# Chunk decays of a state-space mixer: from products on TensorE to a broadcast by DMA, a mask on GpSimd and exponentials head by head

## The diff under test

The running sums of all chunks are brought into rows of heads by a product with a triangle matrix (16 rows now, 80 before), copied by ScalarE into SBUF and stored to a buffer in DRAM. For each group and chunk a DMA broadcasts eight heads' rows (4 KB) over all 128 partitions into one of three buffers. GpSimd puts -1e9 where the causal mask is zero. ScalarE takes the exponential head by head, eight instructions of 128 elements, with a bias per partition that holds log(dt) minus the running sum; so dt is within the exponential, and GpSimd's product of x with dt goes. The segment products and the constants for them go from TensorE, GpSimd and VectorE. PSUM banks that come free let the chunk's output use two banks and its transposes a bank of their own; the transposes of the chunk before now stand behind the state and the off-diagonal product in TensorE's order.

```diff
+    cs_d = nc.dram_tensor("cs_rows", [16, 16, 128], F32, kind="Internal").ap()
...
+        csb = [carve(M_C1 + o * KB, [128, 8, 128], F32) for o in (4, 12, 16)]
...
-        CGRP = [list(range(c0, min(17, c0 + 4))) for c0 in range(0, 17, 4)]
-        NDT = 13 + 5 * len(CGRP)
+        CGRP = [list(range(c0, c0 + 4)) for c0 in range(1, 17, 4)]
+        NDT = 11
...
+            sp.wait_ge(s_cst, 4)
+            sp.dma_start(out=cs_d.rearrange("c h l -> h c l"), in_=csT).then_inc(s_csd, 16)
+            sp.wait_ge(s_csd, 16)
+            for q in range(1, 33):
...
+                g, c = (q - 1) // 16, (q - 1) % 16 + 1
+                if q >= 4:
+                    sp.wait_ge(s_es, 2 * (q - 3))
+                sp.dma_start(out=csb[q % 3], in_=cs_d[c - 1:c, g * 8:(g + 1) * 8, :].partition_broadcast(128)).then_inc(s_csb[q % 3], 16)
...
-            def x_dt(g, c):
-                n, h0, q = tn(c), g * 8, g * 16 + c
-                pool.wait_ge(s_xb, xb_done(g, c))
-                if q >= 3:
-                    pool.wait_ge(s_ymm, q - 2)
-                pool.tensor_tensor(out=h8(xdt_sb[c % 2][:n]), in0=h8(xs_all[:n, c, :]),
-                                   in1=sm["dt"][:n, c, h0:h0 + 8].unsqueeze(2).to_broadcast([n, 8, 64]), op=ALU.mult).then_inc(s_xdt, 1)
+            def cs_mask(g, c):
+                q = g * 16 + c
+                pool.wait_ge(s_csb[q % 3], 16 * ((q + 2) // 3))
+                pool.affine_select(out=csb[q % 3], in_=csb[q % 3], pattern=[[0, 8], [1, 128]], compare_op=ALU.is_ge, fill=-1.0e9, base=0,
+                                   channel_multiplier=-1).then_inc(s_sel, 1)
...
                     gated(g, k)
                     if k + 2 <= 16:
-                        x_dt(g, k + 2)
+                        cs_mask(g, k + 2)
...
-            def segments(g, c, hb):
-                q, h0 = g * 16 + c, g * 8 + hb * 4
-                bk = PSG + hb
-                if q >= 2:
-                    pe.wait_ge(s_es, 2 * (q - 2) + hb + 1)
-                pe.matmul(P[bk][:, :], lhsT=ncsT2[:, c, :], rhs=sel2[:, h0:h0 + 4, :].rearrange("p a b -> p (a b)"), start=True, stop=False)
-                pe.matmul(P[bk][:, :], lhsT=ident_bf[:, :], rhs=mneg4[:, :], start=False, stop=False)
-                for hh in range(4):
-                    mm = pe.matmul(P[bk][:, hh * 128:(hh + 1) * 128], lhsT=sel2[:, h0 + hh, :], rhs=csT2[:, c, :], start=False, stop=hh == 3)
-                mm.then_inc(s_seg, 1)
...
             def y_diag(g, c):
                 q, h0 = g * 16 + c, g * 8
-                pe.wait_ge(s_xdt, q)
-                if q >= 2:
-                    pe.wait_ge(s_t1b, q - 1)
-                if c == 1 and g == 1:
-                    pe.wait_ge(s_yT, q - 1)
-                elif q >= 3:
-                    pe.wait_ge(s_yT, q - 2)
+                bk = PY + q % 2
+                if q >= 3:
+                    pe.wait_ge(s_t1b, q - 2)
...
             def gn_transposes(g, c):
                 q = g * 16 + c
                 pe.wait_ge(s_gn, q)
-
-                pe.wait_ge(s_t1b, q + 1 if c < 16 else q)
-                if c == 16:
+                if q >= 2:
                     pe.wait_ge(s_yT, q - 1)
...
                         y_diag(g, k)
-                    if k + 1 <= 16:
-                        segments(g, k + 1, 0)
                     for m in lists[0]:
                         fill(m)
-                    if k + 1 <= 16:
-                        segments(g, k + 1, 1)
-                    if k >= 2:
-                        gn_transposes(g, k - 1)
                     if k + 1 <= 16:
                         if k + 1 <= 15:
                             states(g, k + 1)
                         y_off(g, k + 1)
+                    if k >= 2:
+                        gn_transposes(g, k - 1)
                     for m in lists[1]:
                         fill(m)
...
-            for q, cl in enumerate(CGRP):
-                c0, nn = cl[0], len(cl)
-                srcp = P[7][:80, 0:nn * 128].rearrange("p (a b) -> p a b", a=nn)
-                dve.wait_ge(s_dtc_act, 7 + 3 * q)
-                dve.tensor_tensor(out=r1[:, 0:nn, :], in0=srcp, in1=hiA[:, 0:nn, :], op=ALU.subtract).then_inc(s_dtc_dve, 1)
...
+            dve.tensor_tensor(out=ldc[:, :, :], in0=sm["ex"], in1=sm["cs"], op=ALU.subtract).then_inc(s_dtc_dve, 1)
...
+            act.activation(out=sm["ex"], in_=sm["ax"], func=AF.Ln).then_inc(s_dtc_act, 1)
...
             def decays(g, c, hb):
                 q = g * 16 + c
-                act.wait_ge(s_seg, 2 * (q - 1) + hb + 1)
+                act.wait_ge(s_sel, q)
                 if q >= 2:
                     act.wait_ge(s_m, 2 * (q - 2) + hb + 1)
-                act.activation(out=es_sb[hb], in_=P[3 + hb][:, :], func=AF.Exp).then_inc(s_es, 1)
+                for hh in range(4):
+                    h = g * 8 + hb * 4 + hh
+                    es = act.activation(out=es_sb[hb][:, hh * 128:(hh + 1) * 128], in_=csb[q % 3][:, hb * 4 + hh, :], func=AF.Exp,
+                                        bias=ldc[:, c, h:h + 1])
+                es.then_inc(s_es, 1)
```

More of the change, by code:

```diff
@@ L89, in build @@
         tri_f = sb("tri_f", [128, 128], F32)
-        mneg4 = sb("mneg4", [128, 512], BF16)
+        ldc = sb("ldc", [128, 17, 16], F32)
         stat = sb("stat", [128, 7, 17], F32)
@@ L109, in build @@
         w_z = [carve(M_LW, [128, 8, 512], BF16), carve(M_C2, [128, 8, 512], BF16)]
-        r1 = carve(M_LW + 8 * KB, [80, 4, 128], F32)
-        r2 = carve(M_LW + 10 * KB, [80, 4, 128], F32)
-        zero_f = carve(M_LW + 12 * KB, [128, 512], F32)
+        csT = carve(M_LW + 8 * KB, [16, 16, 128], F32)
         junk_n1 = carve(M_LW + 14 * KB, [128, 1024], BF16)
         xw_sb = carve(M_LW, [128, 512], BF16)
-        xdt_sb = [carve(M_LW + (1 + i) * KB, [128, 512], BF16) for i in range(2)]
         prev32 = carve(M_LW + 3 * KB, [128, 512], F32)
@@ L131, in build @@
         CT = carve(M_BT + 4352 + 4128, [128, T], BF16)
[L132 to L136, removed]
         DI = carve(M_C1, [128, 16, 128], BF16)
-        sel2 = carve(M_C1 + 4 * KB, [80, 16, 128], BF16)
         nws_bc = carve(M_C1 + 8 * KB, [128, 1024], F32)
-        csT2 = carve(M_C1 + 12 * KB, [80, 17, 128], BF16)
-        ncsT2 = carve(M_C1 + 12 * KB + 4352, [80, 17, 128], BF16)
+        csb = [carve(M_C1 + o * KB, [128, 8, 128], F32) for o in (4, 12, 16)]
+        assert 20 * KB <= 12 * KB + 2 * 4352
         M_SM = M_C1 + 12 * KB + 2 * 4352
@@ L240, in build @@
         s_k = [sem("const_in%d" % i) for i in range(7)]
-        s_dtc_pool = sem("dt_pool_const")
+        s_cst = sem("cs_rows_copied")
+        s_csd = sem("cs_rows_stored")
+        s_csb = [sem("cs_broadcast_in%d" % i) for i in range(3)]
+        s_sel = sem("cs_masked")
         s_dtc_dve = sem("dt_dve")
@@ L250, in build @@
         s_xw = sem("xw_ready")
-        s_xdt = sem("xdt_ready")
         s_cb = sem("cb_mm")
@@ L257, in build @@
         s_pbf = sem("prev_bf_ready")
-        s_seg = sem("seg_mm")
         s_es = sem("es_ready")
@@ L450, in _ @@
             sp.dma_start(out=nws_bc, in_=ssd_nw[0:1, :].partition_broadcast(128)).then_inc(s_k[5], 16)
-            sp.wait_ge(s_ctr, 34)
-            sp.dma_start(out=lv, in_=lvec[:, :, :]).then_inc(s_lv, 16)
+            sp.wait_ge(s_cst, 4)
+            sp.dma_start(out=cs_d.rearrange("c h l -> h c l"), in_=csT).then_inc(s_csd, 16)
+            sp.wait_ge(s_csd, 16)
+            for q in range(1, 33):
+                if q == 20:
+                    sp.wait_ge(s_ctr, 34)
+                    sp.dma_start(out=lv, in_=lvec[:, :, :]).then_inc(s_lv, 16)
+                g, c = (q - 1) // 16, (q - 1) % 16 + 1
+                if q >= 4:
+                    sp.wait_ge(s_es, 2 * (q - 3))
+                sp.dma_start(out=csb[q % 3], in_=cs_d[c - 1:c, g * 8:(g + 1) * 8, :].partition_broadcast(128)).then_inc(s_csb[q % 3], 16)
             sp.wait_ge(s_bdz, 2)
@@ L518, in _ @@
             pool.memset(ap=ones_f[:], constant=1.0).then_inc(s_pool_const, 1)
-            pool.memset(ap=zero_f, constant=0.0).then_inc(s_pool_const, 1)
-            pool.wait_ge(s_pool_const, 3)
+            pool.wait_ge(s_pool_const, 2)
             pool.affine_select(out=ident_bf[:], in_=ones_bf[:], pattern=[[1, 128]], compare_op=ALU.is_equal, fill=0.0, base=0,
@@ L524, in _ @@
                                channel_multiplier=-1).then_inc(s_pool_const, 1)
-            pool.affine_select(out=mneg4[:, :].rearrange("p (a b) -> p a b", a=4), in_=zero_f.rearrange("p (a b) -> p a b", a=4),
-                               pattern=[[0, 4], [1, 128]], compare_op=ALU.is_ge, fill=-30000.0, base=0, channel_multiplier=-1).then_inc(s_pool_const, 1)
             pool.memset(ap=pre[:, :, 0:3], constant=0.0).then_inc(s_prepad, 1)
@@ L531, in _ @@
             pool.dma_start(out=wdt, in_=w_in[:, C_DT:C_DT + 16].rearrange("(kc p) n -> p kc n", p=128)).then_inc(s_k[6], 16)
[L532 to L539, removed]
             pool.wait_ge(s_k[0], 16)
```

(78 more changed lines are left out.)

## The computation

```python
# 16 heads in 2 groups, head width 64, state 128, chunks of 128 tokens
cs   = jnp.cumsum(dt_c * a, axis=2)                       # running sum in a chunk
xdt  = x_c * dt_c[..., None]
seg  = cs[:, :, :, None] - cs[:, :, None, :]
lmat = jnp.exp(jnp.where(causal[:, :, None, None], seg, -jnp.inf))
cb   = jnp.einsum('bclgn,bcsgn->bclsg', c_c, b_c)
y_diag = jnp.einsum('bclsgj,bcsgjp->bclgjp', cb[..., None] * lmat, xdt)
...
y_off = jnp.einsum('bclgn,bcgjpn->bclgjp', c_c, prev) * jnp.exp(cs)[..., None]
y = (y_diag + y_off).reshape(bsz, -1, SSD_WIDTH)[:, pad:]
```

## Where the time went without the edit

| what | value |
|---|---|
| median of 3 runs | 1190.65 us (1188.71 to 1192.77) |
| profiled execution | 1190.32 us, span of the slowest core 1188.6 us |
| spans of the cores | 1183.3 to 1188.6 us |
| TensorE busy | 1095.4 us (92%) |
| VectorE, ScalarE, GpSimd busy | 591.6, 480.4, 273.3 us |
| chain that ended last | TensorE 84%, VectorE 5%, issue 5%, DMA 3%, ScalarE 2% |

### Profiler output for the unedited kernel

How to read it: one execution, slowest core, us unless ns; L and a number is a source line. 1 busy time by engine, 2 the same in 40 slices (tenths; PEclk the granted TensorE clock), 3 DMA queues, 4 the chain that set the end, 5 groups by cost and what they waited for, 6 DMA issues and landing times.

```text
span 1188.6 us, 18949 instructions; the slowest of 8 cores (1183.3 to 1188.6 us)
## 1 busy us (share of the span) xinstructions
PE 1095.4 (92%) x6237; PEld 535.8 (45%) x6354; DVE 591.6 (50%) x812; ACT 480.4 (40%) x867; POOL 273.3 (23%) x265
## 2 busy tenths in 40 slices
PE   2899989999899899898979999999999999999996
PEld 1455455544455444343435554444444444444442
DVE  4654177721488727776845563333333333335566
ACT  5426646664466549888613362111111111112221
POOL 6900068810478532332310000000000000000000
PEclk9899989999899989999989999999999999999999
DMA  9642200000411271110196009104400280001112
GB/s 217 157 65 30 36 2 2 1 1 5 52 20 20 37 181 32 18 18 24 65 201 145 2 19 138 22 1 58 76 1 1 32 129 1 1 1 54 71 72 88
DMA packets 41660, 62.22 MB, mean 52 GB/s; under 512 B 5456, under 2 KB 31056, under 8 KB 41568
## 3 DMA queue, kind: packets, MB, share of 16 engines
q0 software_dynamic: 29920, 28.87, 17.9%
q1 hardware_dynamic: 11648, 32.14, 8.5%
HBM read 81.49 MB, written 8.39 MB: 76 GB/s over the span
## 4 chain that ended last, share of the span: by engine, by line
PE 84%; DVE 5%; issue 5%; DMA 3%; ACT 2%; DVEq 0%; POOL 0%; SPq 0%; ACTq 0%; POOLq 0%
PE P L1091 13%; PE P L1097 13%; PE P L1113 12%; PE P L1004 5%; PE P L788 4%; PE P L700 4%; PE P L974 4%; PE P L772 4%; PE P L807 4%; PE P L693 3%; PE P L996 3%; PE P L943 3%; PE P L952 2%; DMA arena<-w_in 2%; PE P L957 2%
## 5 line engine op out<-in xcount | busy, mean ns | idle before, releaser
L1718 ACT ACTIVATE arena<-P 128x512 f32<-128x512 f32 x88 | 52.3, 597 | 338.8 <-PE P L1091 338.8
L1449 DVE TENSOR_TENSOR arena<-arena,P 128x512 bf16<-128x512 f32 x88 | 60.5, 688 | 232.1 <-PE P L1097 225.9
L1113 PE MATMUL P<-arena 128*128 128x512 bf16 x690 | 157.2, 378 | 10.8 <-DVE arena L1457 9.4
L1091 PE MATMUL P<-arena 128*128 128x512 bf16 x691 | 165.3, 379 | 1.2 <-DVE arena L1417 0.5
L1097 PE MATMUL P<-arena 128*128 128x512 bf16 x688 | 164.8, 379 | 0.8
L1457 DVE TENSOR_TENSOR arena<-arena,P 128x512 f32<-128x512 f32 x128 | 86.9, 686 | 52.5 <-PE P L1113 52.4
L1113 PEld LDWEIGHTS P<-arena 128*128 128x128 bf16 x704 | 64.5, 97 | 101.1 <-issue 35.9
L1097 PEld LDWEIGHTS P<-arena 128*128 128x128 bf16 x704 | 68.9, 98 | 83.1
L1091 PEld LDWEIGHTS P<-arena 128*128 128x128 bf16 x704 | 68.7, 98 | 83.0 <-issue 0.6
L660 POOL DMA_DIRECT2D arena<-w_gate x4 | 3.7, 914 | 338.0 <-PE P L1113 222.3
L641 POOL TENSOR_TENSOR arena<-arena 128x1024 bf16<-128x1024 f32 x16 | 44.4, 2773 | 113.0 <-DVE arena L1341 113.0
(11 more groups left out here) (196 smaller groups left out, 1731.2 us busy)
## 6 DMA issues: line engine op xcount, KB each, us to landing
arena<-x SPq DMA_DIRECT2D x32, 512.0 KB, 7.5
out<-arena SPq DMA_DIRECT2D x16, 512.0 KB, 2.6
arena<-w_in POOLq DMA_DIRECT2D x12, 512.0 KB, 8.2
arena<-w_out SPq DMA_DIRECT2D x8, 512.0 KB, 6.6
arena<-w_in POOLq DMA_DIRECT2D x3, 1024.0 KB, 11.8
arena<-w_gate POOLq DMA_DIRECT2D x2, 1536.0 KB, 15.7
arena<-w_up POOLq DMA_DIRECT2D x2, 1536.0 KB, 24.8
arena<-w_down POOLq DMA_DIRECT2D x2, 1536.0 KB, 32.4
```

Of the source, the lines that this page charges most:

```text
L1091: mm = pe.matmul(P[bg][:, :], lhsT=wgs[sl][:, kc, f * 128:(f + 1) * 128], rhs=u2T[:, kc, tg * 512:(tg + 1) * 512], start=kc == 0, stop=kc ...
L1113: mm = pe.matmul(P[4 + dh][:, :], lhsT=hb[:, f, j * 128:(j + 1) * 128], rhs=wds[sl][:, f, dh * 512:(dh + 1) * 512], start=f == 0, stop=f = ...
L1449: dve.tensor_tensor(out=hb[:, f, :], in0=sgb[step % 2], in1=P[2 + step % 2][:, :], op=ALU.mult).then_inc(s_hf, 1)
L1718: act.activation(out=sgb[step % 2], in_=P[step % 2][:, :], func=AF.Silu).then_inc(s_sg, 1)
```

## Forecast, written ahead of the run

TensorE was taken to set the second loop's pace, with norm waits in the first; after the change, four engines near 5 us waiting for each other. Gains of 9, 4 and 1 us sum to 14: 1177 us, between 1161 and 1196.

## Timing with the edit

Run time went down by 0.64%.

| what | before | after |
|---|---|---|
| median | 1190.56 us (1188.71 to 1192.77, 6 runs) | 1183.34 us (1179.26 to 1185.08, 6 runs) |
| ratio to before, 95% interval | | 0.9936 (0.9917 to 0.9956) |
| span of the slowest core in the profile | 1188.6 us | 1181.3 us |

The kernel is 7.2 us faster. Where that came from shows when the span is cut at the first product of each stage on TensorE (the first score product, for instance, begins a loop). The table has the median over the eight cores.

The account below looks back on a forecast made before the run.

Parts of the forecast that it names:

- What TensorE's relief is worth: Both chunk loops: segment products leave TensorE, about 1.3 us per chunk; at most 32 x 1.3 = 42 us could be won.
- The prices on ScalarE and GpSimd: Per chunk, ScalarE's exponentials take 2.4 us in place of 1.2; GpSimd loses a 1.04 us product, gains a 1.0-2.1 us mask.
- the forecast's way to a slower kernel: Mask and exponentials at their dear ends, chain closing on itself: chunk 6.4 us instead of 6.05, about 1200 us; slower 0.22.
- The broadcasts stay hidden: Chunk loops: transfers of 512 KB per chunk, issued about two chunks ahead, should stay hidden.
- The first loop, forecast at 4 us: First loop over 16 chunks: 4 us gained, as fewer fills leave the norm's chain exposed.
- the chain through the norm: First loop: part of TensorE's idle time is waiting for the chunk's norm; fewer fills leave that chain exposed.
- The second loop, forecast at 9 us: Second loop: four in-order engines near 5 us wait for each other; chunk about 5.5 us instead of 6.05, 9 us gained.
- Ahead of the loops: Before the chunk loops: 1 us gained because the splitting into three parts goes.

## Looking back

### Why the direction and the range were right and the size was not

The change made the kernel 7.2 us faster (ratio 0.9936, interval 0.9917 to 0.9956), where 14 us were forecast. The main cause of the gain is that TensorE was relieved of the segment products, about 1.3 us a chunk; leaving those products out of the old kernel from the second chunk of each group on, and nothing else, made it 1176.50 us against 1188.8 us. The main cause why the change gave only 7.2 us is that the norm on VectorE was held up by GpSimd in the second loop. One added wait, by which GpSimd's gate lets the norm of the chunk before go first, brought the changed kernel to 1173.21 us. That the total still fell inside the range forecast, 1161 to 1196 us, is in part luck: the first loop gave 5.4 us more than forecast, and the second 6.6 us less.

- **What TensorE's relief is worth.** The forecast took 42 us as the most to be won and expected other engines to keep two thirds of it. In size that held: with the products left out alone, the loops got 8.2 and 6.7 us shorter, 15 us. But 14 us had been forecast with the longer lists of ScalarE and GpSimd counted in, and the 15 us came without them. Of the part that was kept back, some went into a norm held for 3.51 us, which the forecast did not have.
- **The prices on ScalarE and GpSimd.** Forecast were 0.3 us for an exponential of 128 elements, and 1.0 to 2.1 us for the mask. Measured were 0.31 us, 2.44 us a chunk, and 1.09 us. Both held; the mask came at its cheap end, so the forecast's way to a slower kernel, with both at their dear ends, did not come about.
- **The broadcasts stay hidden.** They did: 3.8 us at the median from issue to landing, and GpSimd had no idle time ahead of the mask.
- **The first loop, forecast at 4 us, gave 9.4 us.** Before, TensorE waited 7.3 us for the norm in this loop, and a chunk took 5.9 us. After, most of its middle part runs at 5.07 us a chunk, which is one round of ScalarE's list. The step that was off is the pace: the forecast left the chain through the norm in charge and did not add up ScalarE's list for this loop. With the exponentials in two instructions without their bias the loop fell by a further 5.0 us, so ScalarE's list was the limit there.
- **The second loop, forecast at 9 us, gave 2.4 us.** This is the step that failed: "about 5.5 us in the second loop" left room for engines that wait for each other's results, but not for VectorE being held by GpSimd inside an instruction. In two chunks of every core the norm took about 4.5 and 3.5 us, where it takes 0.74 us undisturbed and at most 1.51 us in the other chunks. On the slowest core TensorE's transposes waited 3.81 us for the longer one, and the granted clock was 0.64 in the 3.4 us behind it. With the norm let in first, the second loop fell from 102.3 to 95.8 us, a gain of 8.9 us against the old kernel's 104.7, which is the size forecast.
- **Where the hold comes from.** It is not GpSimd's unbroken stretch alone. In the changed kernel 156 norms began beside a GpSimd instruction that others followed without a gap, and all got in behind that one; the old kernel had 154 such norms, none above 1.41 us. In the traces a norm of over 3 us always starts right behind the issue of a weight load by GpSimd (0.94 us) or in its last 0.05 us. There it is held through the three or four GpSimd instructions that read SBUF and follow, and ends 0.55 us behind the last one that reads. All 16 norms of the changed kernel that began right behind such an issue were held. With the added wait 16 more began there, but GpSimd paused behind its first instruction, and they took 1.44 to 1.46 us. So the load's issue marks the place, by the traces; why the norm gets no turn there is open, and moving the loads was not tried. That the hold needs no mask is shown: the old kernel without the segment products had one of 3.51 us on every core. In the old kernel as it was, paced by TensorE, the norm nearest to a load's issue began 1.12 us behind it and took 0.93 us.
- **Ahead of the loops** 1 us was forecast, for the splitting of the sums into three parts, and none came: the stage with the running sums took 38.1 us after and 37.9 before. A further 1.8 us were lost before the dt projection, but two variants with the same work there took 81.2 and 81.0 us in that stage, less than the 82.3 us before, so a cost of the change there is not shown.

The Trainium skill, "SBUF — State Buffer", section "Who interferes with whom", states that a VectorE instruction with two SBUF inputs contends with a GpSimd instruction that reads SBUF, and not with one that only writes it. The trace agrees: the norm, with both operands in SBUF, was held for up to 4.53 us, while VectorE's products and sums of the same width with one operand in PSUM took 0.67 to 0.69 us in both loops, whether or not a GpSimd instruction that reads SBUF ran beside them. And the second long norm ended while GpSimd ran the first of two memsets, 0.55 us behind the mask that preceded them (norm until 390.94; start, length, engine, line):

```profile
389.30 1.09 POOL L563 TENSOR_SCALAR_AFFINE_SELECT arena<-arena 128x1024 f32<-128x1024 f32 x1
390.34 0.95 POOL L612 MEMSET arena<- 128x1024 f32 x1
```

The Trainium skill, "ScalarE: Activation LUTs", section "What ACT_TABLE_LOAD costs", gives 280 ns + 0.833 ns per element for an activation with a bias per partition and an overlap of about 93 ns between neighbours. Worked out from these figures, an estimate, 128 elements take 387 ns, and 294 ns each in a row. The trace is close to it: 388 ns, and 305 to 310 ns in a row.

### What to carry to other kernels

When the pacing engine is relieved, add up the whole list of each other engine for one round of the loop, and expect no better than the pace of the longest: here, in the first loop, 5.07 us on ScalarE, not what the relieved engine would need. Then look in the new trace for single instructions that take several times their usual time: the old pace may have kept them apart from what now holds them up. Here the norm, a VectorE instruction with two SBUF operands, came to start right behind GpSimd's issue of a weight load, and was shut out for three or four GpSimd instructions. A wait that gives the short instruction on the chain its turn before the long ones beside it cost no work and moved the ratio to the old kernel from 0.9936 to 0.9868.

### What the runs showed of the hardware that was not expected

A VectorE instruction with two SBUF operands that starts beside a busy GpSimd mostly gets its turn: 156 of 156 norms ended 0.54 to 0.55 us behind the one GpSimd instruction beside which they began, although the next one followed without a gap, and that next one took 1.60 us in place of 1.14. Right behind the issue of a weight load by GpSimd it got no turn before GpSimd paused or stopped reading SBUF: 4.53 us beside four instructions, 3.46 to 3.51 us beside three, up to 4.82 us in all runs, each ending 0.55 us behind the last one that read SBUF. Why these differ is open. Shortening ScalarE's list brought more of the long ones, not fewer: three in the second loop on six of the eight cores where every core had two, and the loop only 0.7 us shorter.
